# A hybrid decoder layer on eight cores: own-token weights used as plain f32, weight pieces in 28 places, and another order of the chunks

## The diff under test

Own chunks no longer split their weights. `own` multiplies the f32 piece as it landed by the 64 f32 tokens, one product for each row block, even blocks into the upper, odd blocks into the lower half of the output, as `wq` did. Only the pieces of `gk`, `fk` and `fv` are split, three chunks ahead (`AHEAD`), ScalarE forming `hi` and VectorE the whole of `lo`; GpSimd does nothing for it. The four operands above are copied once, in f32. The places for pieces become 28 (`SLOTS`), each with the step from which it is free. The gate product reads four groups of 32 rows, of which 16 are zero, one for each head. The order of chunks and of the steps behind them is new, and the store of the result is two DMAs.

```diff
 ORDER = [(chunk[:-1], int(chunk[-1])) for chunk in """
-    gk0 gq1 fq1 gq0 gk1 fq0 fq2 fk0 fq3 fv0 gog0 gog1 gog2 fk1 gog3 gv0 gv1 fv1 gv2 zg0 gv3 zg1 fk2 zg2 zg3 fk3 bg3
-    fv2 bg2 zf0 zf1 bg0 fv3 bg1 zf3 zf2 bf0 bf1 bf2 bf3 wo0 wo1 wo2 wo3 wq0 wq1 wq2 wq3 wq4 wq5 wq6 wq7""".split()]
+    gk0 gk1 gq1 gq0 fk0 fq1 fq0 fq2 fq3 fv0 gog0 gog1 gog2 gog3 fk1 gv0 gv1 gv2 gv3 fv1 zg0 zg1 fk2 zg2 zg3 bg3 bg2
+    fv2 bg0 bg1 zf0 zf1 zf2 zf3 fk3 fv3 bf0 bf1 bf2 bf3 wo0 wo1 wo2 wo3 wq0 wq1 wq2 wq3 wq4 wq5 wq6 wq7""".split()]
...
+KEY_VALUE = [n for n, (name, _, _) in enumerate(PIECE_ORDER) if name in BY_KEY + BY_ROW]
+SPLIT = 4
+AHEAD = 3
+SPLIT_AT = [[n for n in KEY_VALUE[2:] if max(n // 2 - AHEAD, 0) == chunk] for chunk in range(len(ORDER))]
...
+SLOTS = [(112 + 4 * s, 0, "once") for s in range(FIRST_ONES)]
+SLOTS += [(128 + 4 * s, 0, None) for s in range(6)]
+SLOTS += [(120 + 4 * s, behind_step("gla_decay"), "decay") for s in range(2)]
+SLOTS += [(192, behind_step("fq_fold"), "q_turned")]
...
+    for n in range(PIECES):
+        s = min(range(len(SLOTS)), key=lambda s: (free[s], s))
         place.append(s)
         before.append(held[s])
         held[s] = n
+        free[s] = PIECES if n < FIRST_ONES else n + 1 - (2 * AHEAD if n in PART_OF and n > 2 * AHEAD else 0)
...
+                before = BEFORE[n]
+                if before in PART_OF:
+                    sp.wait_ge(S["lo_made"], PART_OF[before] + 1)
+                elif before is not None:
+                    sp.wait_ge(S["piece_used"], before + 1)
...
-            sp.dma_start(out.rearrange("t (h c) -> h t c", h=2), Y[:, :]).then_inc(S["y_stored"], 16)
+            for half in range(2):
+                sp.dma_start(out[:, half * HALF:(half + 1) * HALF], Y[half * OWN:(half + 1) * OWN, :]).then_inc(S["y_stored"], 16)
...
-            for n in range(SPLIT_PIECES):
-                pool.wait_ge(S["hi_made"], n + 1)
-                r, s = raw[PLACE[n]], PART[n]
-                pool.tensor_tensor(lo[s][:, SHARE:], r[:, SHARE:], hi[s][:, SHARE:].bitcast(F32), ALU.subtract
-                                   ).then_inc(S["lo_pool"], 1)
...
                 for kk in range(4):
                     k, c = 4 * half + kk, slice(kk * COLS, (kk + 1) * COLS)
+                    e = k % 2
                     stand = AXS[:, i, k, :] if name == "gv" else OPERAND[name][:, k, :]
-                    for part, w in enumerate((hi, lo)):
-                        mm = pe.matmul(bank[:, place:place + COLS], stand, w[s][:, c], start=begins and kk == 0 and part == 0,
-                                       stop=(k == KD - 1 and part == 1), skip_group_check=name == "bf")
+                    mm = pe.matmul(bank[e * OWN:(e + 1) * OWN, place:place + COLS], stand, raw[PLACE[n]][:, c],
+                                   start=begins and kk < 2, stop=k >= KD - 2, skip_group_check=name == "bf")
...
                     for h in range(GLA_HEADS):
-                        mm = pe.matmul(PS[4 + h][:, :], wg2[:, h * P:(h + 1) * P], gg1T[:, :], start=True, stop=True)
+                        r = slice(h * 2 * RANK, (h + 1) * 2 * RANK)
+                        mm = pe.matmul(PS[4 + h][:, :], wg2[r, :], gg1T[r, :], start=True, stop=True)
...
-                dve.tensor_tensor(lo[s][:, 0:SHARE], raw[PLACE[n]][:, 0:SHARE], hi[s][:, 0:SHARE].bitcast(F32), ALU.subtract
-                                  ).then_inc(S["lo_dve"], 1)
+                j = PART_OF[n]
+                dve.wait_ge(S["hi_made"], j + 1)
+                dve.tensor_tensor(lo[j % SPLIT][:, :], raw[PLACE[n]][:, :], hi[j % SPLIT][:, :].bitcast(F32), ALU.subtract
+                                  ).then_inc(S["lo_made"], 1)
```

More of the change, by code:

```diff
@@ L119, in behind_step, with places @@
     return 2 * next(n for n, steps in enumerate(EXTRAS) if (step, 0) in steps) + 2
-def places(last, count, more):
-    held = {s: None for s in range(count)}
+KEY_VALUE = [n for n, (name, _, _) in enumerate(PIECE_ORDER) if name in BY_KEY + BY_ROW]
+PART_OF = {n: j for j, n in enumerate(KEY_VALUE)}
+KV_END = KEY_VALUE[-1] + 1
+KV_NEAR_END = KEY_VALUE[-3] + 1
+SPLIT = 4
+AHEAD = 3
+SPLIT_AT = [[n for n in KEY_VALUE[2:] if max(n // 2 - AHEAD, 0) == chunk] for chunk in range(len(ORDER))]
+FIRST_ONES = 4
+SLOTS = [(112 + 4 * s, 0, "once") for s in range(FIRST_ONES)]
+SLOTS += [(128 + 4 * s, 0, None) for s in range(6)]
+SLOTS += [(120 + 4 * s, behind_step("gla_decay"), "decay") for s in range(2)]
+SLOTS += [(192, behind_step("fq_fold"), "q_turned")]
+SLOTS += [(112 + 4 * s, GV_END, "gv_used") for s in range(2)]
+SLOTS += [(104, behind_step("gla_norm"), "squares_read")]
+SLOTS += [(84 + 4 * s, behind_step("gla_turn"), "gla_turned") for s in range(2)]
+SLOTS += [(kb, KV_NEAR_END, "kv_near_end") for kb in (152, 156, 168, 172)]
+SLOTS += [(kb, KV_END, "kv_used") for kb in (160, 164, 176, 180, 40, 44)]
+SLOT_KB = [kb for kb, _, _ in SLOTS]
+def places():
+    free = [since for _, since, _ in SLOTS]
+    held = [None] * len(SLOTS)
     place, before = [], []
-    for n in range(last):
-        held.update({count + s: GV_END - 1 for s, since in enumerate(more) if since == n})
-        s = min(held, key=lambda s: (-1 if held[s] is None else held[s], s))
+    for n in range(PIECES):
+        s = min(range(len(SLOTS)), key=lambda s: (free[s], s))
         place.append(s)
@@ L132, in places @@
         held[s] = n
+        free[s] = PIECES if n < FIRST_ONES else n + 1 - (2 * AHEAD if n in PART_OF and n > 2 * AHEAD else 0)
     return place, before
[L136 to L146, removed]
[3 rows of a table removed]
[L150 to L155, removed]
+PLACE, BEFORE = places()
 GATHERS = [(group, k) for group in range(HEAD_GROUPS) for k in range(TOPK)]
@@ L240, in decoder_layer @@
         AT0 = at("gla_scores0", [P, COLS], F32, 112)
[L241 to L249, removed]
+        AXS = at("gla_tokens", [P, GLA_HEADS, KD, OWN], F32, 112)
+        raw = [at(f"piece_raw{s}", [P, PIECE], F32, kb) for s, kb in enumerate(SLOT_KB)]
+        hi = [at(f"piece_hi{s}", [P, PIECE], F32R, 152 + 4 * s) for s in range(SPLIT)]
+        lo = [at(f"piece_lo{s}", [P, PIECE], F32R, 152 + 4 * (SPLIT + s)) for s in range(SPLIT)]
+        XS = at("x_ownT", [P, KD, OWN], F32, 184)
         BQ = at("fox_q_blocks", [P, PAIRS, P], F32, 188)
@@ L255, in decoder_layer @@
         misc_rows = at("misc_rows", [P, T], F32, 92)
-        wq_more = [at(f"piece_more{s}", [P, PIECE], F32, RAW_KB[RAWS + s]) for s in range(max(PLACE) + 1 - RAWS)]
-        wg2 = at("w_g2", [RANK, T], F32, 80)
-        gg1T = at("gg1T", [RANK, T], F32, 82)
+        wg2 = at("w_g2", [P, P], F32, 80)
+        gg1T = at("gg1T", [P, T], F32, 82)
         ff_abs = at("ff_abs", [FOX_HEADS, T], F32, 84)
@@ L342, in decoder_layer @@
         x_loaded = [sem(f"x_loaded{part}") for part in range(4)]
-        raw_loaded = [sem(f"raw_loaded{s}") for s in range(max(PLACE) + 1)]
+        raw_loaded = [sem(f"raw_loaded{s}") for s in range(len(SLOTS) - 4)] + x_loaded
+        loads_before = [0] * (len(SLOTS) - 4) + [1] * 4
         cb_loaded = [sem(f"cb_loaded{b}") for b in range(2)]
@@ L1050, in _ @@
                     rest(k // 4)
-            rest(2)
             dve.wait_ge(S["misc_hi"], 1)
@@ L1419 @@
         "w_pieces": np.stack(pieces),
-        "w_small": np.concatenate([ff, np.zeros_like(ff), gg1, np.zeros_like(gg1)], axis=1).reshape(KD, P, OWN).transpose(1, 0, 2),
+        "w_small": np.concatenate([ff, gg1, ff, gg1], axis=1).reshape(KD, P, OWN).transpose(1, 0, 2),
         "b_fgate": arr("b_fgate").reshape(FOX_HEADS, 1),
-        "w_g2": arr("w_gla_g2"),
+        "w_g2": np.concatenate([half for h in range(GLA_HEADS) for half in
+                                (np.zeros((RANK, P), x.dtype), arr("w_gla_g2")[:, h * P:(h + 1) * P])], axis=0),
         "b_g2": arr("b_gla_g2").reshape(GLA_HEADS, P).T,
```

163 lines of the change are left out of this document (64 added, 99 removed), and 19 rows, old and new, of tables (BEHIND, LEAD).

## The program it belongs to

```
proj = x @ w_in                       # 1024 columns each for fq, fk, fv, gv, gog, zf, zg; 512 for gq, gk; 16 for ff, gg1
fox  = softmax over keys of (fq fk / 8 + cumulated log forget gates, causal) @ fv        # 16 heads of 64
gla  = gated linear attention of gq, gk, gv, decay from gg1 @ w_gla_g2 + b               # 4 heads, key 128, value 256
gla  = rms_norm(gla) * silu(gog)
y    = (sigmoid(zf) * (fox @ w_br_fox) + sigmoid(zg) * (gla @ w_br_gla)) @ w_o
x    = layer_norm(alpha * x + y)
# expert mixer: per token 8 heads x 16 experts out of 16384, by product keys
q    = x @ peer_wq ;  s = q . subkeys ;  top 16 of 16 x 16 sums
x    = layer_norm(alpha * x + sum over the 128 experts of gate * gelu(x . u[e]) * v[e])
```

## The kernel as it stood

| | us |
|---|---|
| median of 3 runs | 514.41 (511.41 to 524.84) |
| the profiled execution | 512.3 |
| its span on core 4, the slowest | 510.5 |
| spans of the other cores | 504.5 to 508.7 |
| TensorE busy | 373.3 (73%) |
| VectorE, ScalarE, GpSimd busy | 306.4, 185.9, 202.9 |

### Profiler output for the unedited kernel

How to read it: one execution, slowest core, us unless ns; L and a number is a source line. 1 busy time by engine, 2 the same in 40 slices (tenths; PEclk the granted TensorE clock), 3 DMA queues, 4 the chain that set the end, 5 groups by cost and what they waited for, 6 DMA issues and landing times.

```text
span 510.5 us, 6038 instructions; the slowest of 8 cores (504.5 to 510.5 us)
## 1 busy us (share of the span) xinstructions
PE 373.3 (73%) x2154; PEld 264.2 (52%) x2154; DVE 306.4 (60%) x576; ACT 185.9 (36%) x278; POOL 202.9 (40%) x176
## 2 busy tenths in 40 slices
PE   6999699999999889989589937534744454434560
PEld 2868679988797669979587725101211111111110
DVE  2666869545757961695857516999944444444352
ACT  3679454245756875456743202312000000000001
POOL 4464434235565743555734270125463222231000
PEclk9988799999999989989898986667687667676685
DMA  7996376228654959496979699999999999999970
GB/s 225 304 269 215 111 223 207 83 51 280 220 155 133 322 164 322 149 288 199 301 239 288 203 284 332 342 336 336 342 340 317 340 341 337 338 341 343 320 271 21
DMA packets 28196, 130.60 MB, mean 256 GB/s; under 512 B 3476, under 2 KB 3540, under 8 KB 19846
## 3 DMA queue, kind: packets, MB, share of 16 engines
q0 software_dynamic: 9216, 67.11, 38.9%
q1 hardware_dynamic: 17558, 60.91, 38.2%
q10 hardware_dynamic: 1392, 2.20, 1.7%
HBM read 129.91 MB, written 0.29 MB: 255 GB/s over the span
## 4 chain that ended last, share of the span: by engine, by line
PE 38%; DMA 25%; DVE 17%; issue 7%; ACT 5%; POOL 2%; another core or an unknown queue 2%; ACTq 0%; SPq 0%; POOLq 0%; DVEq 0%
DMA gathered<-in_uv_tab,expert 22%; PE bank L773 9%; DVE piece_lo L1042 7%; PE bank L792 7%; PE bank L740 5%; PE bank L808 3%; PE bank L1029 2%; PE bank L871 2%; PE bank L758 2%; POOL piece_lo L477 2%; DMA piece_raw<-in_w_pieces 2%; DMA c_scratch<-ff_sum 2%; DVE u_products L1359 1%; ACT piece_hi L509 1%
## 5 line engine op out<-in xcount | busy, mean ns | idle before, releaser
L477 POOL TENSOR_TENSOR piece_lo<-piece_raw,piece_hi 128x384 fp32r<-128x384 f32 x88 | 132.6, 1532 | 134.0 <-ACT piece_hi L509 134.0
L1029 PE MATMUL bank<-gathered,select 128*64 128x512 f32 x256 | 88.2, 853 | 88.6 <-DVE select L1370 88.6
L1042 DVE TENSOR_TENSOR piece_lo<-piece_raw,piece_hi 128x640 fp32r<-128x640 f32 x88 | 104.5, 1222 | 49.3 <-ACT piece_hi L509 48.0
L1359 DVE CUSTOM_DVE_ANT_0 u_products<-gathered,x_rows 128x1024 f32<-128x1024 f32 x64 | 77.3, 1227 | 66.1 <-DMA gathered<-in_uv_tab,expert 66.0
L497 POOL DMA_INDIRECT gathered<-in_uv_tab,expert x64 | 65.2, 1019 | 127.2 <-PE bank L1029 90.1
L509 ACT ACTIVATE piece_hi<-piece_raw 128x1024 fp32r<-128x1024 f32 x88 | 88.8, 1053 | 62.8 <-PE bank L773 26.3
L1029 PEld LDWEIGHTS bank<-gathered,select 128*64 128x64 f32 x256 | 23.9, 196 | 152.9 <-DVE select L1370 104.2
L713 ACT ACTIVATE coefficients<-u_dots 128x4 f32<-128x4 f32 (+2 forms) x18 | 3.7, 205 | 150.4 <-DVE u_dots L1359 150.4
L792 PE MATMUL bank<-piece_hi,x_own_parts 128*128 128x256 f32 x144 | 40.1, 311 | 6.2 <-DVE piece_lo L1042 5.3
L792 PE MATMUL bank<-piece_lo,x_own_parts 128*128 128x256 f32 x144 | 38.6, 300 | 0.0
L773 PE MATMUL bank<-piece_hi,xT_hi 128*128 128x256 f32 x128 | 36.5, 285 | 0.7 <-POOL piece_lo L477 0.7
(11 more groups left out here) (267 smaller groups left out, 616.2 us busy)
## 6 DMA issues: line engine op xcount, KB each, us to landing
piece_raw<-in_w_pieces SPq DMA_DIRECT2D x98, 512.0 KB, 6.6
piece_more<-in_w_pieces SPq DMA_DIRECT2D x6, 512.0 KB, 9.7
xT_raw<-in_xT SPq DMA_DIRECT2D x4, 512.0 KB, 9.7
x_rows_raw<-in_x_rows SPq DMA_DIRECT2D x1, 2048.0 KB, 13.2
c_rows<-c_scratch ACTq DMA_DIRECT2D x16, 128.0 KB, 4.7
subkeysT<-in_subkeys SPq DMA_DIRECT2D x1, 1024.0 KB, 7.5
gathered<-in_uv_tab,expert POOLq DMA_INDIRECT x64, 29.8
x_own_rows<-in_x_own SPq DMA_DIRECT2D x2, 256.0 KB, 4.8
```

Of the source, the lines that this page charges most:

```text
L477: pool.tensor_tensor(lo[s][:, SHARE:], r[:, SHARE:], hi[s][:, SHARE:].bitcast(F32), ALU.subtract).then_inc(S["lo_pool"], 1)
L1029: mm = pe.matmul(PS[0][half * OWN:(half + 1) * OWN, :], sel[b % 2][:, k - first, :], tiles[n % TILES][:, D + half * HALF:D + (half + 1) * ...
L1042: dve.tensor_tensor(lo[s][:, 0:SHARE], raw[PLACE[n]][:, 0:SHARE], hi[s][:, 0:SHARE].bitcast(F32), ALU.subtract).then_inc(S["lo_dve"], 1)
L1359: dve.tensor_tensor_reduce(out=u_junk[n % 2][:, :], in0=tiles[n % TILES][:, 0:D], in1=X1[:, :], scale=1.0, scalar=0.0, op0=ALU.mult, op1=A ...
```

## Forecast, written ahead of the run

Two limits in turn: TensorE's mixer, with 39 us lost to waits and lower clock, then DMA's expert gather, of fixed length from `wq0`. The profiled 512.3 us less a gain of 23.7 gave 488.6; range 479 to 502.

## On the chip

New time over old: 0.956, so faster.

The changed kernel takes 491.11 us in the median (488.04 to 513.19), the kernel before 511.41 in the same series: a ratio of 0.956 (95% interval 0.952 to 0.960), faster. A few executions of either fell into a state in which one die runs at a lower clock; the comparisons leave them out. The profiled execution took 488.04, forecast were 488.6. That the two agree so well is partly luck: errors cancelled, as shown further down.

A forecast was written before the change was run, and what follows sets the result against it.

The forecast's parts named there:

- Size of the mixer's gain: Stretch before `wq0`: losses to waits and lower clock fall from 39 to 18.7 us; with the gate product, gain 23.7.
- the wait ahead of `fv0`: TensorE before `fv0`: both halves load and split serially through one buffer; new wait of 7 us, bounds 6 and 13.
- the lower clock behind it: TensorE after the new wait at `fv0`: the clock comes back late, costing 2.6 us more.
- Own products "0": Own chunks in the mixer: 544 f32 instructions at 0.119 us, as `wq` does, leave TensorE's work unchanged, 0 us.
- mode changes "+3": Own chunks, switching between 128-column and 64-column products: 0.09 us each, some 32 new, +3 us, between 0 and 5.
- Gate product: Mixer's gate product: four row groups of 32 overlap, 4.7 us becomes 1.2, so -3.4 us, bounds 0 and -3.5.
- The quarter: Gate product's expected time with four row groups fully overlapping: 1.2 us, out of a range of 1.2 to 4.7.
- "The split": Mixer: most of the 39 us lost come from splitting own pieces, with waits on `piece_lo` and lower clock behind them.
- Fixed length from `wq0`: From first `wq` product to end: fixed length, 230.8 us on core 4, 230.0 on core 0; end follows `wq0`.
- Store: Result store as two DMAs, 7.2 us before: one more issue against half the bytes each; 0, between -3 and +0.7.
- Loads: SP's in-order weight loads: two landings of 3.2 us at `fv0` cause one new 7 us wait, which happens once.
- Gathers held: Rival, expert gather: gather 7 waits for the last `wq` piece, up to 3.5 us of idle DMA; 492 us, chance 0.15.

The follow-up runs named there:

- one_group: Changed kernel with seven of eight f32 products of an own chunk in the upper half of the output, no longer alternating column groups: 518.26 us in one execution.
- gate_one_row_group: Changed kernel with the four gate products reading the same 32 rows one after the other instead of four row groups: 488.26 us, ratio 0.961.
- the table of four: Changed kernel with old or new order and places, ratios to the kernel before: both old 1.008, old order only 0.971, old places only 0.978, both new 0.956.
- late_rows: Changed kernel with the loads of own rows and layer norm gains issued behind piece wq0 instead of behind the last bf piece: 479.31 us, ratio 0.942.
- one_store: Changed kernel with the result stored by one DMA over 128 partitions instead of two of 64: 492.08 us, ratio 0.965.

## Afterwards

### Why the prediction was right, point by point

- **Size of the mixer's gain.** Forecast 23.7, measured 24.1 by the start of `wq0` in the median of the cores. It was walked on core 4, which moved by 28.9 (279.7 to 250.8), so a part of the agreement is luck. The named waits held, but the items moved: the wait ahead of `fv0` was 8.1 to 9.4 us on the eight cores (forecast 7, within 6 to 13), since the first half took 6.27 to land, not 3.2; the lower clock behind it cost the 2.6 forecast.
- **Own products "0" and mode changes "+3".** These two terms failed: together they were a gain of about 4 us, an estimate from the pitches, outside the bounds of 0 to 5. In a run of 80 instructions the pitch is 0.108 (8.64 us), in single chunks 1.88 us instead of 1.92. At 0.108, 544 instructions are 6.5 us fewer than at 0.12; a chunk by itself is 0.15 longer than 16 x 0.108, some 2.4 for 16 runs. `wq` had this pitch before: the 9.55 us for 80 instructions of the earlier trace rows end with eight products of a fold, and by the timeline the first 48 start within 5.18 us (287.60 to 292.78), 0.108 each. So 0.119 was misread. The gap at the change is 0.20 from start to start (107.58 to 107.78) instead of 0.12, as forecast from the earlier trace rows. The Trainium skill has a change of tiling mode drain TensorE (TensorEngine Tiling (Array Packing), Key Properties); the trace agrees, at the smaller of the two prices. The Trainium skill has true FP32 take four passes (FP8 and Floating Point Precision, TensorE Precision Notes). one_group points the same way: an f32 product of 256 columns, two instructions of 0.193, costs 0.386 us there with one of eight still alternating, against 0.122 for an fp32r one (96 in 11.75).
- **Gate product.** Forecast -3.4. The row fell by 3.59 (4.66 to 1.07); 2.56 of it are the row groups, by gate_one_row_group, the rest is the clock. The quarter came out near for two reasons, not one.
- **Why there were waits.** "The split" was too short a reason. Removing it pays only with the new places or the new order, and most with both, as the table of four shows.
- **Fixed length from `wq0`.** This step failed. It was 223.0 us before and 228.3 after, without the store; the two cores used to test it differed by only 5.2 us, too little to tell it from the real limit. What is constant in the changed kernel is the time from the last fv product: 254.6 to 255.6 on all cores. That the end came about 231 us after `wq0`, as forecast (231.2 before, 231.7 after, with the store), is luck.
- **Store.** Forecast 0, between -3 and +0.7; -4.9 measured. The term was outside its bounds: it was priced by bytes, where by the packets the pattern's outermost dimension decides. With the step above it cancelled: +5.3 and -4.9.
- **Loads.** SP's queue was walked at `fv0` only. Its stop at the own rows, 8.0 us before and 28.0 now, was missed; late_rows puts it at 7 to 9 us.
- **Gathers held** came true without its price: GpSimd stands 17.16 us ahead of the eighth gather (core 5), issued 36.0 us after `wq0` (priced at 36.7), but DMA is at 0.97 through it. It moves the seven gathers issued before (4.39 of 5.50 MB), which `wq` loads had pushed back (5.51 of 6.36 MB from 255.4 to 274.2 us).

```profile
291.36 0.94 POOL L497 DMA_INDIRECT gathered<-in_uv_tab,expert  x1 [17.16 <-PE bank L804]
```

### What to carry to other kernels

When a stage looks fixed, look for the event from which its limiting resource runs without a pause, and test it on cores that differ, or in a run that moves one event and not the other. Follow every queue to its longest wait: a small load that waits holds up the large ones behind it, and moving it is one line. Put a long dimension outermost in a DMA on the path. A transfer table that gives two halves of one step the same buffer makes load, round and subtract serial, whatever the number of buffers.

### What the hardware showed that was not expected

- A store of 256 KB whose pattern has 2 outermost took 7.2 us to complete (0.64 to issue), and 1.8 as two DMAs of 64 rows each (1.15 to issue both), on all cores of before, one_store and the changed kernel.
- f32 products in two column groups in turn run at 0.108 us per instruction of 256 columns, in one group at 0.193 with one of eight still alternating; the earlier trace rows has 0.43 for 512 columns.
- Products of 32 rows in four row groups took 1.07 us where the same four in one row group took 3.63.
- After TensorE stood 9.4 us a chunk of 96 products took 14.3 us at a granted clock of 0.80, after 3.0 us 13.2 at 0.87, at full clock 11.7.
